# One gather for two experts: a mixture-of-experts loop whose body handles a pair

### What does this kernel compute?

```python
def moe_ffn(x, router, wg, wu, wd):
    logits = (xt @ router).astype(jnp.float32)
    top_val, top_idx = lax.top_k(logits, TOP_K)
    top_w = jax.nn.softmax(top_val, axis=-1)
    out = jnp.zeros((bsz * seq, d), jnp.float32)
    for e in range(N_EXPERTS):
        gate_e = jnp.sum(jnp.where(top_idx == e, top_w, 0.0), axis=-1)
        out = out + gate_e[:, None] * swiglu(xt, wg[e], wu[e], wd[e])
    return out.astype(x.dtype).reshape(bsz, seq, d)
```

### What was edited?

The gather takes two experts at once: `sel` and `xe` have 256 slots, a matmul has 256 columns, and a gather is again 32 matmuls, now into eight half-blocks (two blocks of the width by 256 slots fill a bank) instead of four. ScalarE and VectorE empty four of them each. The body of the loop handles two experts (`half` 0 and 1): only the second gathers, for the next pair, and only the second selects (`select_expert` in groups 2 and 3, `select_places` in 4 and 5). The loop makes three passes and the last pair is written out. Ahead of the first gather both experts of the first pair are selected.

```diff
-        xe_h = sb("xe_h", [P, KD, CAP], F32R)
-        xe_l = sb("xe_l", [P, KD, CAP], F32R)
+        xe_h = sb("xe_h", [P, KD, 2 * CAP], F32R)
+        xe_l = sb("xe_l", [P, KD, 2 * CAP], F32R)
-        sel = sb("sel", [P, TB, CAP], F32R)
+        sel = sb("sel", [P, TB, 2 * CAP], F32R)
...
-        gather_order = [(("xe", 0), 6), (("xe", 1), 1), (("xe", 2), 3), (("xe", 3), 2)]
+        gather_order = [(("xe", i), b) for i, b in enumerate((6, 1, 3, 2, 0, 7, 6, 1))]
...
+        def pair_order(last):
+            return [((half,) + label, b) for half in range(2) for label, b in expert_order(half == 1 and not last)]
...
-            with nc.Fori(0, NE - 1, engines=[eng.engine], hint_back_edge=True) as e:
-                body(Expert(second, e))
-            body(Expert(second, NE - 1, last=True))
+            with nc.Fori(0, NE // 2 - 1, engines=[eng.engine], hint_back_edge=True) as pair:
+                body(Expert(second, pair, 0)), body(Expert(second, pair, 1))
+            body(Expert(second, NE // 2 - 1, 0, last=True)), body(Expert(second, NE // 2 - 1, 1, last=True))
...
             def gathered(x):
-                evac_e(x, xe_h[:, 0:4, :], "xe", 0, src=by(P))
-                evac_e(x, xe_l[:, 0:4, :], "xe", 2, src=by(P))
+                for i in (0, 2, 4, 6):
+                    evac_e(x, (xe_h, xe_l)[i // 4][:, 2 * (i % 4):2 * (i % 4) + 2, :], "xe", i, src=by(2 * CAP))
...
             def gather(x, sel_made):
                 pe.wait_ge(S("sel"), sel_made)
-                for i in range(4):
-                    src, kk = (ht_h, ht_l)[i // 2], 4 * (i % 2)
+                for i in range(8):
+                    src, kk = (ht_h, ht_l)[i // 4], 2 * (i % 4)
                     b = room_e(x, "xe", i)
-                    for k in range(4):
+                    for k in range(2):
                         for tb in range(TB):
-                            ins = pe.matmul(b[:, P * k:P * k + CAP], src[:, tb, P * (kk + k):P * (kk + k + 1)],
+                            ins = pe.matmul(b[:, 2 * CAP * k:2 * CAP * (k + 1)], src[:, tb, P * (kk + k):P * (kk + k + 1)],
                                             sel[:, tb, :], start=tb == 0, stop=tb == TB - 1)
                     done_e(x, ins, "xe", i)
...
                     if g + 1 < GR_MOE:
                         up_e(x, "u", g + 1)
-                    elif not x.last:
-                        gather(x, x.it + (2 + x.second))
+                    elif x.gathers:
+                        gather(x, x.pair + (x.second * (NE // 2) + 2 + x.second))
                     down_e(x, g)
-                if not x.last:
-                    for i in range(4):
+                if x.gathers:
+                    for i in range(8):
                         x.taken(pe, "xe", i)
-                    b, n = Expert(x.second, x.e).at("g", 0)
+                    b, n = Expert(x.second, x.pair, 0).at("g", 0)
                     pe.wait_ge(bank_free[b], n + body_uses[b])
+                    up_half(x, "g", 0, 0, bank[b], ahead=1)
+                elif not x.last:
+                    b, n = Expert(x.second, x.pair, 1, x.in_last).at("g", 0)
+                    pe.wait_ge(bank_free[b], n)
                     up_half(x, "g", 0, 0, bank[b], ahead=1)
...
-                    if g == 2:
-                        select_expert(order)
-                    if g == 4:
-                        select_places(order)
+                    if x.half == 1 and g in (2, 3):
+                        select_expert(order, g - 2)
+                    if x.half == 1 and g in (4, 5):
+                        select_places(order, g - 4)
+                if x.gathers:
+                    gathered(x)
                 if not x.last:
-                    gathered(x)
                     lo_e(x, "g", 0, 0, ahead=1), lo_e(x, "g", 0, 1, ahead=1)
...
-            select_expert(link), select_places(link)
+            select_expert(link, 0), select_expert(link, 1), select_places(link, 0), select_places(link, 1)
             dve.wait_ge(S("h_scaled"), TB)
```

More of the change, by code:

```diff
@@ L310, in hybrid_kernel @@
         rt = sb("rt", [P, 12, TB, NE])
-        rs = sb("rs", [P, 10, TB])
+        rs = sb("rs", [P, 12, TB])
+        PLACE, WEIGHT = (0, 10), (1, 11)
         cur = sb("cur", [P, 4])
@@ L405, in __call__, with expert_order @@
                 self.eng.wait_ge(self.sem, self.start + self.n)
-        gather_order = [(("xe", 0), 6), (("xe", 1), 1), (("xe", 2), 3), (("xe", 3), 2)]
-        def expert_order(last):
+        gather_order = [(("xe", i), b) for i, b in enumerate((6, 1, 3, 2, 0, 7, 6, 1))]
+        def expert_order(gathers):
             order = [(("g", 0), 0), (("u", 0), 2)]
@@ L422, in expert_order @@
                     order += [(("y", 0), 4), (("y", 1), 5)]
-            if not last:
+            if gathers:
                 order += gather_order
             return order + [(("sc", q), (7, 6, 3, 1)[q]) for q in range(4)]
+        def pair_order(last):
+            return [((half,) + label, b) for half in range(2) for label, b in expert_order(half == 1 and not last)]
         def numbered(order):
@@ L434, in hybrid_kernel, with __init__, times @@
         gather_plan, gather_uses = numbered(gather_order)
-        body_plan, body_uses = numbered(expert_order(False))
-        last_plan, last_uses = numbered(expert_order(True))
+        body_plan, body_uses = numbered(pair_order(False))
+        last_plan, last_uses = numbered(pair_order(True))
         class Expert:
-            def __init__(self, second, e, last=False):
-                self.e, self.last, self.start = e, last, e is None
-                self.it = second * NE + (0 if e is None else e)
+            def __init__(self, second, pair, half=0, last=False):
+                self.pair, self.half, self.start = pair, half, pair is None
+                self.last = last and half == 1
+                self.gathers = half == 1 and not last
                 self.second = second
-                self.plan = gather_plan if e is None else last_plan if last else body_plan
+                self.plan = gather_plan if pair is None else last_plan if last else body_plan
+                self.in_last = last
+            def times(self, k, more=0):
+                n = k * (self.second * NE + self.half) + more
+                return n if self.pair is None else self.pair * (2 * k) + n
             def at(self, *label):
-                b, k = self.plan[label]
-                n = bank_uses[b] + k + self.second * (gather_uses[b] + (NE - 1) * body_uses[b] + last_uses[b])
+                b, k = self.plan[label if self.start else (self.half,) + label]
+                n = bank_uses[b] + k + self.second * (gather_uses[b] + (NE // 2 - 1) * body_uses[b] + last_uses[b])
                 if not self.start:
-                    n = self.e * body_uses[b] + (n + gather_uses[b])
+                    n = self.pair * body_uses[b] + (n + gather_uses[b])
                 return b, n
@@ L798, in hi_e @@
                 s, turn = moe_slot(j)
-                act.wait_ge(raw_full[s], x.it * (16 * PER_SLOT) + (filled[s] + 16 * (turn + 1)))
-                act.wait_ge(S("split_free"), x.it * N_MOE + (N_SPLIT + j - SPLIT + 1))
+                act.wait_ge(raw_full[s], x.times(16 * PER_SLOT, filled[s] + 16 * (turn + 1)))
+                act.wait_ge(S("split_free"), x.times(N_MOE, N_SPLIT + j - SPLIT + 1))
                 act.activation(whi[(N_SPLIT + j) % SPLIT], raw[s], ACT.Copy).then_inc(S("hi_full"), 1)
@@ L1005, in expert @@
                         evac_e(x, et_h[g % 2], "t", g, src=by(P), frees=False)
+                if x.gathers:
+                    gathered(x)
                 if not x.last:
-                    gathered(x)
                     hi_e(x, "g", 0, 0, ahead=1), hi_e(x, "g", 0, 1, ahead=1)
-                act.wait_ge(S("gslot"), x.it + 1)
+                act.wait_ge(S("gslot"), x.times(1, 1))
                 for i in range(2):
@@ L1450, in halves @@
                 j = moe_at[kind, g, half] + ahead * N_MOE
-                pe.wait_ge(S("lo_full"), x.it * N_MOE + (N_SPLIT + j + 1))
+                pe.wait_ge(S("lo_full"), x.times(N_MOE, N_SPLIT + j + 1))
                 m = (N_SPLIT + j) % SPLIT
@@ L1468, in up_half @@
                 wh, wl = (w.rearrange("p (k n) -> p k n", k=4) for w in halves(x, kind, g, half, ahead))
+                slots = slice(CAP * ((x.half + ahead) % 2), CAP * ((x.half + ahead) % 2) + CAP)
                 for k in range(4):
-                    x_h, x_l = xe_h[:, 4 * half + k, :], xe_l[:, 4 * half + k, :]
+                    x_h, x_l = xe_h[:, 4 * half + k, slots], xe_l[:, 4 * half + k, slots]
                     mm(b[0:CAP, :], x_h, wh[:, k, :], half == 0 and k == 0, False)
@@ L1503, in pass_start @@
                     pe.matmul(b[:, 0:3 * P], ident, negd, start=True, stop=True)
-                gather(x, 1 if x.second == 0 else NE + 2)
-                for i in range(4):
+                gather(x, 1 if x.second == 0 else NE // 2 + 2)
```

(43 more changed lines are left out.)

### What did one profiled run look like?

The page is one execution under the profiler, slowest core; times in us unless marked ns, Lnnn a source line. Parts: engine busy times, 40 slices in busy tenths (PEclk is TensorE's granted clock), DMA queues, the critical chain, the costliest instruction groups (busy, mean ns, idle before and its releaser), DMA issues.

```text
span 1722.7 us, 23738 instructions
## 1 busy us (share of the span) xinstructions
PE 1669.3 (97%) x8895; PEld 1417.0 (82%) x8895; DVE 1338.8 (78%) x1217; ACT 990.1 (57%) x866; POOL 299.9 (17%) x395
## 2 busy tenths in 40 slices
PE   8999899999999999999999999999999999999994
PEld 8887879999888788788888888888888888888883
DVE  4778774454566877698888888898898888898895
ACT  4224334443321443577777777777777777776772
POOL 7817510890400751000000000000000000000000
PEclk9999999999999898899999999999999999999997
DMA  8431375555444136599899899999999999998990
GB/s 277 146 124 56 123 239 191 182 187 174 136 125 140 60 123 216 197 372 377 316 367 378 318 364 359 341 357 357 348 363 348 354 368 326 371 368 326 355 377 36
DMA packets 224705, 454.10 MB, mean 264 GB/s; under 512 B 7323, under 2 KB 69837, under 8 KB 224637
## 3 DMA queue, kind: packets, MB, share of 16 engines
q1 hardware_dynamic: 223024, 448.33, 73.1%
q0 software_dynamic: 1504, 4.82, 1.0%
q10 hardware_dynamic: 108, 0.03, 0.0%
HBM read 452.09 MB, written 1.05 MB: 263 GB/s over the span
## 4 chain that ended last, share of the span: by engine, by line
PE 87%; DVE 4%; POOL 3%; issue 2%; ACT 2%; DMA 0%; DVEq 0%; POOLq 0%; SPq 0%; ACTq 0%
PE bank L1027 80%; PE bank L1463 2%; PE bank L1530 1%; ACT split L801 1%; PE bank L1107 1%; PE bank L1251 1%; PE bank L1261 1%; DVE y_l L1971 1%; PE bank L1549 1%; PE bank L1550 0%; PE bank L1114 0%; POOL ys L743 0%; POOL stat L656 0%; DVE h_t L1623 0%; DVE stat L1613 0%
## 5 line engine op out<-in xcount | busy, mean ns | idle before, releaser
L1609 DVE TENSOR_TENSOR split<-raw,split 128x2048 fp32r<-128x2048 f32 x336 | 768.5, 2291 | 111.2 <-ACT split L801 106.8
L801 ACT ACTIVATE split<-raw 128x2048 fp32r<-128x2048 f32 x336 | 645.2, 1923 | 198.9 <-PE bank L1027 198.9
L1027 PE MATMUL bank<-split,xe_h 128*128 128x512 f32 x1792 | 576.0, 393 | 1.1 <-DVE xe_l L1936 1.1
L1027 PEld LDWEIGHTS bank<-split,xe_h 128*128 128x128 f32 x1792 | 337.2, 188 | 72.7 <-DVE split L1609 2.0
L1027 PE MATMUL bank<-split,xe_l 128*128 128x512 f32 x896 | 349.5, 390 | 0.0
L1027 PE MATMUL bank<-split,et_h 128*128 128x512 f32 x896 | 286.7, 391 | 3.2 <-DVE et_l L1957 2.1
L655 POOL TENSOR_SCALAR stat<-stat 128x1 f32<-128x1 f32 (+1 forms) x10 | 1.9, 194 | 1161.8 <-DVE stat L1617 1157.1
L1027 PEld LDWEIGHTS bank<-split,et_h 128*128 128x128 f32 x896 | 169.1, 189 | 38.9 <-DVE et_l L1957 2.3
L1027 PEld LDWEIGHTS bank<-split,xe_l 128*128 128x128 f32 x896 | 168.9, 188 | 33.6
L1027 PE MATMUL bank<-split,et_l 128*128 128x512 f32 x448 | 175.1, 391 | 0.0
L1601 DVE TENSOR_TENSOR split<-raw,split 128x2048 fp32r<-128x2048 f32 x33 | 79.2, 2402 | 80.8 <-ACT split L793 80.7
(11 more groups left out here) (407 smaller groups left out, 2274.9 us busy)
## 6 DMA issues: line engine op xcount, KB each, us to landing
raw<-in_moe_w_gate_dram SPq DMA_DIRECT2D x112, 1024.0 KB, 5.6
raw<-in_moe_w_up_dram SPq DMA_DIRECT2D x112, 1024.0 KB, 6.2
raw<-in_moe_w_down_dram SPq DMA_DIRECT2D x112, 1024.0 KB, 5.6
raw<-in_w_in_dram SPq DMA_DIRECT2D x36, 1024.0 KB, 5.2
raw<-in_ffn_w_gate_dram SPq DMA_DIRECT2D x11, 1024.0 KB, 5.3
raw<-in_ffn_w_up_dram SPq DMA_DIRECT2D x11, 1024.0 KB, 5.4
raw<-in_ffn_w_down_dram SPq DMA_DIRECT2D x11, 1024.0 KB, 5.0
raw<-in_w_o_dram SPq DMA_DIRECT2D x8, 1024.0 KB, 5.0
```

What stands on the lines that cost most here:

```text
L801: act.activation(whi[(N_SPLIT + j) % SPLIT], raw[s], ACT.Copy).then_inc(S("hi_full"), 1)
L1027: ins = pe.matmul(dst, lhs, rhs, start=start, stop=stop)
L1609: dve.tensor_tensor(wlo[m], raw[s], whi[m].bitcast(F32), ALU.subtract).then_inc(S("lo_full"), 1)
```

### How long did it take before?

| | |
|---|---|
| time, median of 3 (lowest to highest) | 1724.08 us (1724.06 to 1724.4) |
| the profiled execution's own time, its span | 1724.44 us, 1722.7 us |
| busy: TensorE, VectorE, ScalarE, GpSimd | 97%, 78%, 57%, 17% |
| chain that ended last: TensorE, VectorE, ScalarE | 87%, 4%, 2% |
| granted TensorE clock over the span | 0.985 of full speed |
| read from HBM | 452.09 MB, 263 GB/s |
| the experts, from 700 us to 1690 us: TensorE, VectorE, ScalarE busy | 984.63, 867.22, 733.19 us |

### Faster or slower?

New time over old: 1.0105, so slower.

| | before | changed |
|---|---|---|
| median (lowest to highest) | 1724.07 us (1720.04 to 1724.4, 4 runs) | 1740.42 us (1740.16 to 1740.85, 4 runs) |
| profiled execution: own time, span | 1724.44, 1722.7 us | 1740.85, 1739.0 us |
| granted TensorE clock over the span | 0.985 | 0.981 |

The ratio is 1.0105, 95% interval 1.009 to 1.0121: 16.3 us more, where 2.5 us less had been forecast (range 1717 to 1725.5 us).

A forecast was written before the change was run, and what follows sets the result against it. The prediction took TensorE to bound the experts, busy 984.63 of 990 us. It summed 5.4 us gained, less 1.3 for wider gathers and 1.6 for the second selection, to 2.5 us less: 1721.6 us, range 1717 to 1725.5 us.

The forecast's parts named there:

- a wait where a gather is taken away: Four boundaries in the middle of pairs: TensorE would wait for et_l, so each gains 1.36 us, not 3.52; 5.4 us.
- a small price for the wider gathers and the second selection: Costs at the four remaining gathers, 1.3 us in all, and ahead of the first one, 1.6 us.
- nothing from the loop: At TensorE's back edges: fewer of them give nothing, as it shows no idle time there but the short wait for y_l.
- selection ahead of the first gather: VectorE's chain makes a second selection there: select_expert 1.03 us and select_places 0.61 us, 1.6 us, all on the path.
- a gather of 256 columns: Each of the four remaining gathers grows by 0.3 us, as a matmul of 256 columns takes 0.12 us.
- the strongest way to the slower side: Three boundaries between pairs: VectorE late with et_l and the low parts, 2 us each, giving 1727.6 us; slower had 0.09.

### Why was the prediction wrong?

The forecast was 2.5 us less, and 16.3 us more were measured. The prediction expected a wait where a gather is taken away, a small price for the wider gathers and the second selection, and nothing from the loop. The stages between the experts' scatters (the matmuls that add an expert's output to the tokens), in one trace of each kernel, give the sum; et_l is the low part of the activations, which VectorE makes, and the loss by half clock is worked out as half of its stretch:

| term | forecast, us | in the traces, us |
|---|---|---|
| four gathers gone in the middle of pairs, less the wait for et_l | -5.4 | -5.6 |
| remaining gathers and selection ahead of the first | +2.9 | +3.0 |
| TensorE waits for code at two back edges, and half clock behind | none | +10.7 |
| stops of ScalarE and VectorE in the last pair, and half clock | none | +6.4 |
| half clock after the first wait for et_l | none | +1.7 |
| sum | -2.5 | +16.2 |

**The main cause is TensorE's code at the back edge.** The prediction put the loop at nothing, since TensorE had no idle time at the back edges (the jumps to the loop's head) of the one-expert body. That is the step that failed: it carried this over to a body twice as long. The one-expert body, 79 KB, was loaded in its first pass and ran six more times with no block fetched; for two experts it is 154 KB and comes in anew with every pass. At both jumps back TensorE stood still for 3.57 and 3.73 us, while one block of code was fetched in each gap, and ran 3.4 us at half clock behind each: 10.7 of the 16.3 us. Moving the loop's head within a 16 KB block, with the same body, took both gaps away: 1.0046 (1.003 to 1.0062) of the time of before instead of 1.0105 (1.009 to 1.0121), 0.59% or 10.2 us. Writing the experts out on TensorE, without a loop, took both gaps away as well but gave back only 0.29%, 5 us (1.0076, 1.0054 to 1.0097): in its trace the clock was at half in other places, among them 5.5 us behind a stop in the last pair that had left it at full in the changed kernel's trace. The row for the first gap:

```profile
963.36 0.49 PE L1039 MATMUL bank<-split,xe_h 128*128 128x512 f32 x1 [3.57 <-issue]
```

**It isn't the length alone.** The kernel before with a body of two experts, each with its own gather, also reloaded in each pass, took 1.0002 of its time (0.9991 to 1.0013), and with TensorE's eight experts written out 0.9996. In that two-expert body and in the changed kernel with its loop moved, a block was fetched some microseconds ahead of the jump. In the changed kernel none was fetched in the 24 us ahead of it, and one in the gap. The Trainium skill, Runtime: NRT & Kernel Launch, section "Instruction fetch mechanics", gives TensorE 128 KiB for code, filled in blocks of 16 KiB, and says that a taken branch whose target lies outside the current window of two blocks must wait until it is fetched. The size of 128 KiB agrees with the traces, as 79 KB stayed and 154 KB did not, and so does the stop. The window of two blocks doesn't agree: 79 KB are five, and they ran six more times without a fetch. Nor did each such branch cost something: two bodies that were reloaded in each pass show no gap at a back edge.

The place isn't all of it either. With the four middle gathers left out of the two-expert body, the first back edge of one execution stopped TensorE for 4.03 us, and the second, the same branch of the same program, not at all. And when the two-expert body with its own gathers was moved so that its head and closing branch lie about as in the changed kernel, its ratio was 1.0017 (1.0004 to 1.003). Its trace shows no gap at a back edge, though no block was fetched in the 20 us ahead of the first, but it is of one of the two shortest of ten executions (1719.53 us); the other eight took 1724.22 to 1727.89 us and have no trace. So it is shown that moving the loop removed these gaps, and not which places are good, nor why.

**The last pair.** It is written out behind the loop, so ScalarE and VectorE fetch code in the middle of an expert. In the changed kernel ScalarE stopped for 5.28 us and TensorE behind it for 3.17 us; VectorE stopped for 3.28 us and TensorE for 2.27 us, with half clock behind. In each stop one packet of code moved, and the queue of the weights was busy all that time (102.7% and 101.3% of the DMA engines' time). The kernel before, whose last expert is written out too, has such a stop once, 1.10 us on TensorE. Being written out isn't enough for the long ones: the two-expert body with its own gathers has its last pair written out as well, and TensorE waited 1.04 and 1.13 us there. The long stops were in the changed kernel's trace, in that of its loop moved (3.08 and 2.27 us) and in that without a loop on TensorE (3.24 and 2.27 us). That fetching code is their cause is read from the traces and not shown; no run moved the code of these two engines.

**What was right.** The gather stood in a hole. Removing it gave TensorE a wait of 2.09 us for the low part of the activations, and 1.4 us of 3.52 were gained: in the changed kernel with its loop's head moved, an expert whose boundary lost its gather took 123.1 us, against 124.5 before. The selection ahead of the first gather cost 1.63 us (1.64 forecast), and a gather of 256 columns 0.4 us more (0.3 forecast). What the prediction held for the strongest way to the slower side, VectorE late by 2 us at the boundaries between pairs, didn't come: those experts took 124.9 us, the 0.4 us of the wider gather more.

**The waits put the clock at risk.** The prediction took 2.1 us of waiting as 2.1 us. In the changed kernel the clock fell after two of five waits for et_l. In the kernel with the loop's head moved, an expert without its gather took 124.7 us where the clock fell, and 123.1 us where it didn't: a fall takes the gain of 1.4 us and 0.2 us more. Taking out the four middle gathers alone, 14.1 us of TensorE's work, gave the kernel with the two-expert body nothing, 1.0028 (1.0003 to 1.0053) against 1.0002, as in its trace two such falls and a gap of 4.03 us at a back edge came in their place. One of its five executions took 1719.69 us, against 1727.84 to 1729.14 us of the others, so the loss doesn't come each time.

**The first gather** had a fall of the clock too, which nearly cancelled. It ran at half clock in the changed kernel (stretch: length, busy time (instructions) of PE, PEld, DVE, ACT and POOL, clock, DMA share, GB/s):

```profile
701.00:704.30 3.30, 3.30 (x18) 3.30 (x17) 0.80 (x2) 1.19 (x2) 0.00 (x0) 0.51 0.00 0
```

Its matmuls of 256 columns start every 0.2 us there (16 in the 3.28 us from 700.67 us on), where at full clock it is one every 0.12 us. From its first matmul to the first product it took 6.69 us, against 5.19 in the kernel with the loop's head moved, whose clock stayed at full: 1.5 us lost. The experts' first products, which had the half clock before (from 704.5 to 707.9 us), ran at full clock here and got 1.7 us back.

### What carries over to other kernels?

Before a loop's body is lengthened, look in the trace at whether its code queue is silent in the loop: a body that was held cost nothing at the jump; for one that was reloaded it hung, among other things, on where the loop lies in its 16 KB blocks, and an edit ahead of it can move that. Where gaps that the profile puts down to "issue" stand at the back edges, try another place for the loop's head first, or write the loop out on the engine that bounds the time; both took the gaps away here, though the second gave back only half as much time. Take several executions before judging such a move, as one kernel's differed by up to 9 us. And work that fills a wait is worth only the part that outlasts the wait, less what the clock takes when TensorE stands still.

### What did the runs show of the hardware?

- TensorE: 79 KB of loop code, once loaded, ran six more passes without a fetch; a body of 154 KB was loaded anew in each pass, in blocks of 16 KB. The kernel before with its experts written out on TensorE streamed 28 blocks from 820 to 1570 us without a stop, at 0.9996 (0.9986 to 1.0006) of the time.
- One block of code moved in each stop of 3.6 to 4.0 us on TensorE, of 5.3 us on ScalarE and of 3.3 us on VectorE, while the weights' queue took 88 to 103% of the DMA engines' time.
- The same back edge of one program went both ways in one execution: without the middle gathers the first one stopped TensorE for 4.03 us and the second not at all.
- After a wait of 2.1 to 2.5 us for et_l TensorE's clock fell to half two times of five in the changed kernel; after a stop of 3.17 us it stayed at full there, and after the same stop, 3.24 us, it fell in the kernel with TensorE's experts written out.
